# Stick-breaking layer: six projections as seven block products each, with the weight differences formed on GpSimd

**Profile.** The page is one execution under the profiler, slowest core; times in us unless marked ns, Lnnn a source line. Parts: engine busy times, 40 slices in busy tenths (PEclk is TensorE's granted clock), DMA queues, the critical chain, the costliest instruction groups (busy, mean ns, idle before and its releaser), DMA issues.

```text
span 1630.3 us, 25071 instructions
## 1 busy us (share of the span) xinstructions
PE 1554.6 (95%) x10678; PEld 1033.4 (63%) x10678; DVE 476.7 (29%) x928; ACT 264.3 (16%) x667; POOL 75.7 (5%) x138
## 2 busy tenths in 40 slices
PE   9998999999989999999999999899999999999999
PEld 7855655565555676465556555455888688758874
DVE  4951000000000313440000000001436788246642
ACT  1021000000000212210000000001232343321331
POOL 0000000000000000000000000000000532101220
PEclk9999999999999999999999999999999999999999
DMA  9789999999999962599999999999334233334420
GB/s 389 303 349 383 426 426 430 427 428 428 428 427 427 425 270 103 185 372 425 428 428 427 428 428 427 428 427 427 134 129 155 95 113 131 128 115 148 151 104 26
DMA packets 39813, 502.50 MB, mean 308 GB/s; under 512 B 4416, under 2 KB 4672, under 8 KB 7104
## 3 DMA queue, kind: packets, MB, share of 16 engines
q1 hardware_dynamic: 39744, 501.52, 74.7%
HBM read 500.45 MB, written 1.05 MB: 308 GB/s over the span
## 4 chain that ended last, share of the span: by engine, by line
PE 80%; DVE 7%; DMA 6%; SPq 3%; ACT 2%; issue 2%; another core or an unknown queue 0%; DVEq 0%; ACTq 0%
PE ps L965 14%; PE ps L990 12%; PE ps L1425 10%; PE ps L827 8%; PE ps L1054 6%; PE ps L859 6%; DMA apart<-in_expert_up 6%; PE ps L944 3%; PE ps L1013 3%; SPq L642 3%; DVE arena L2396 2%; PE ps L1382 2%; PE ps L1210 2%; PE ps L1231 2%; ACT arena L1870 1%
## 5 line engine op out<-in xcount | busy, mean ns | idle before, releaser
L965 PE MATMUL ps<-x_tok,tables_sb 128*128 128x256 f32 x1216 | 304.2, 393 | 0.0
L965 PEld LDWEIGHTS ps<-x_tok,tables_sb 128*128 128x128 f32 x1216 | 219.9, 190 | 103.7 <-issue 77.9
L990 PE MATMUL ps<-ring,arena 128*32 128x256 f32 x3056 | 183.5, 382 | 7.4 <-ACT arena L1870 5.9
L827 PE MATMUL ps<-spare,ring 128*128 128x256 f32 x768 | 167.1, 380 | 1.1 <-DVE spare L2273 1.1
L2512 DVE TENSOR_TENSOR arena<-arena,ps 128x128 f32<-128x128 f32 x64 | 18.4, 288 | 493.7 <-ACT arena L1875 493.7
L827 PEld LDWEIGHTS ps<-spare,ring 128*128 128x128 f32 x768 | 145.5, 190 | 21.5 <-DVE spare L2273 1.3
L990 PEld LDWEIGHTS ps<-ring,arena 128*32 128x32 f32 x3056 | 90.3, 109 | 92.7 <-issue 29.2
L1425 PE MATMUL ps<-ring 128*128 128x256 f32 x480 | 110.6, 383 | 0.0
L1054 PE MATMUL ps<-arena 128*32 128x512 f32 x768 | 92.3, 598 | 14.1 <-ACT arena L1870 14.1
L1425 PEld LDWEIGHTS ps<-ring 128*128 128x128 f32 x480 | 89.5, 190 | 16.7 <-issue 4.6
L859 PE MATMUL ps<-ring,arena 128*128 128x512 f32 x224 | 98.6, 595 | 1.1 <-DVE arena L2448 0.6
(11 more groups left out here) (312 smaller groups left out, 1511.0 us busy)
## 6 DMA issues: line engine op xcount, KB each, us to landing
ring<-in_expert_up SPq DMA_DIRECT2D x90, 2048.0 KB, 40.2
ring<-in_stream SPq DMA_DIRECT2D x43, 2048.0 KB, 8.5
arena<-in_expert_down SPq DMA_DIRECT2D x32, 2048.0 KB, 40.2
apart<-in_expert_up SPq DMA_DIRECT2D x16, 2048.0 KB, 43.6
arena<-in_expert_down SPq DMA_DIRECT2D x32, 1024.0 KB, 41.0
tables_sb<-in_expert_up SPq DMA_DIRECT2D x16, 2048.0 KB, 41.9
spare<-in_expert_down SPq DMA_DIRECT2D x16, 2048.0 KB, 40.2
ring<-in_expert_up SPq DMA_DIRECT2D x6, 1024.0 KB, 7.0
```

The costliest lines, as they stand in the source:

```text
L827: ins = pe.matmul(o, w[:, k, m * P:(m + 1) * P], xT[:, k, :], start=(k == 0), stop=(k == KT - 1))
L965: pe.matmul(ps[:, b, 0:TOK], ident, x[:, 0, 0:TOK], start=True, stop=True, skip_group_check=True)
L990: ins = pe.matmul(ps[q * SLOTS:(q + 1) * SLOTS, 4 + e % 2, 0:TOK] .rearrange("p (g n) -> p g n", g=2), xg[:, 4 * half + k, e * SLOTS:(e + ...
```

**Timings so far.**

| what | value |
|---|---|
| time, median of 3 (lowest, highest) | 1634.39 us (1631.82, 1635.96) |
| the profiled execution's own time, its span | 1632.03 us, 1630.3 us |
| busy in the span: PE, DVE, ACT, POOL | 1554.6, 476.7, 264.3, 75.7 us |
| mean granted TensorE clock | 0.996 |
| DMA busy tenths, slices 13 to 20 of 40 (40.8 us each) | 9 9 6 2 5 9 9 9 |
| GB/s in the same slices | 428 425 270 103 185 372 425 428 |

**Task.**

```python
def stick_breaking_attention(x, w_qkv, w_o):          # x: 256 x 1024
    qkv = jnp.einsum("bsd,de->bse", x, w_qkv)         # w_qkv: 1024 x 3072
    ...                                               # 16 heads of 64
    z = jnp.einsum("bhqd,bhkd->bhqk", qb, kb) * scale # scale = 1/8
    log_keep = jnp.where(causal, jax.nn.log_sigmoid(-z), 0.0)
    later = lax.cumsum(log_keep, axis=3, reverse=True) - log_keep
    a = jnp.where(causal, jnp.exp(jax.nn.log_sigmoid(z) + later), 0.0)
    outs.append(jnp.einsum("bhqk,bhkd->bhqd", a, vb))
    ...
    return jnp.einsum("bse,ed->bsd", o, w_o)
```

**Modification.** Each of the six chunks is a product of two 2 x 2 block matrices (256 tokens x 1024 by 1024 x 512). It is now formed by seven products of half-size blocks instead of eight. For this, four sums of blocks of x are formed once on VectorE (128 x 512 each), four differences of blocks of each weight chunk on GpSimd (128 x 1024 each, 24 in all, from the end of the norm on, six buffers), three results of each chunk are copied out by ScalarE (128 x 256), and four additions per chunk on VectorE put the blocks together. A q or k product is 8 matmuls with 128 moving columns, a v product 4 matmuls with 256. The scale 1/8 moves from the copy of q into the mask addition. The two chunks of the next layer for `TABLED` and `APART` are loaded after the last projection, since these places now hold the sums.

```diff
+            def stick_sums():
+                g = base[STICK]
+                if MOE0 in on:
+                    pool.wait_ge(chunk_done, g - QUAD_CHUNKS + APART + 1)
+                    pool.wait_ge(sem("x_half"), 2 * (STICK - first))
+                for n in range(4 * n_early):
+                    c, q = divmod(n, 4)
+                    w = slot8[slot(g + c)]
+                    if q == 0:
+                        arrive(pool, g + c)
+                    if n >= STICK_SUMS:
...
+                    w11, w12, w21, w22 = (w[:, 4 * a_:4 * a_ + 4, TOK * b_:TOK * b_ + TOK]
+                                          for a_ in range(2) for b_ in range(2))
+                    a_, b_ = ((w12, w11), (w22, sk_w_sum[(n - 1) % STICK_SUMS]), (w22, w12),
+                              (w21, sk_w_sum[(n - 2) % STICK_SUMS]))[q]
+                    pool.tensor_tensor(sk_w_sum[n % STICK_SUMS], a_, b_, ALU.subtract)\
+                        .then_inc(sem("w_sums"), 1)
...
+                def product(c, n):
...
+                    if n in (2, 3, 5):
+                        pe.wait_ge(sem("kept"), 3 * no + (2, 3, 5).index(n) + 1)
+                    if n in (1, 2, 4, 6):
+                        pe.wait_ge(sem("w_sums"), 4 * no + (1, 2, 4, 6).index(n) + 1)
+                    if n == 6:
+                        pe.wait_ge(sem("added"), 4 + 2 * no + 1)
...
+                    o, i, m, opens = (
+                        (ps[:, b, left], x1[:, low], w[:, low, left], True),
+                        (ps[:, b + 1, left], sk_x_sum[0], t1, True),
+                        (ps[:, b, left], sk_x_sum[1], t2, False),
+                        (ps[:, b + 1, left], sk_x_sum[2], w[:, high, right], False),
+                        (ps[:, b + 1, right], sk_x_sum[3], t3, True),
+                        (ps[:, b, right], x1[:, high], w[:, high, left], True),
+                        (ps[:, b + 1, right], x2[:, high], t4, False))[n]
+                    if c % 3 == 2:
+                        for k in range(4):
+                            ins = pe.matmul(o, i[:, k, :], m[:, k, :], start=(opens and k == 0),
+                                            stop=(k == 3), skip_group_check=True)
                     else:
...
+                        for h in range(2):
+                            for k in range(4):
+                                ins = pe.matmul(o[:, h * P:(h + 1) * P],
+                                                m[:, k, h * P:(h + 1) * P], i[:, k, :],
+                                                start=(opens and h == k == 0), stop=(k == 3),
+                                                skip_group_check=True)
+                    ins.then_inc(chunk_done if n == 6 else sem("product"), 1)
...
-                channels(g, 4)
-                wait_x(pe, STICK)
-                channels(g + 1, 6)
...
-                quarter(3, 0)
+                products(0, 0, 7)
+                products(1, 0, 7)
+                products(2, 0, 3)
+                z(0)
+                products(2, 3, 7)
+
+                products(3, 0, 2)
                 z(1)
                 later(0)
-                quarter(3, 1)
-                quarter(3, 2)
+                products(3, 2, 5)
                 mix(0)
 
-                quarter(3, 3)
+                products(3, 5, 7)
                 z(2)
                 later(1)
...
+                products(4, 0, 3)
                 mix(1)
...
+                def keep(c, n):
...
+                    act.activation(sk_kept[n], ps[:, b + (n == 1), 0:TOK], ACT.Copy)\
+                        .then_inc(sem("kept"), 1)
...
+                def beside(c):
...
+                    step.add(dve.tensor_tensor(sk_kept[1], sk_kept[1], ps[:, b + 1, TOK:], add))
+                    dve.tensor_tensor(sk_blocks(c)[1], sk_words(c, sk_kept[2]),
+                                      sk_words(c, ps[:, b + 1, 0:TOK]), add)\
+                        .then_inc(sem("added"), 1)
...
-                    order = (0, 1, 2, 3, 8, 4, "low", 10, "block", "high", 5, "head", 9)
+                    order = (0, 1, 2, 3, 6, 7, 8, 4, "low", 10, "block", "high", 5, "head", 9)
...
+                    elif j == TABLED and stage == MOE1 and STICK in on:
+                        sp.wait_ge(chunk_done, base[STICK] + 6)
```

More of the change, by code:

```diff
@@ L58 @@
 FREED_AT = (2, 3, 5)
+STICK_SUMS = 6
 IN_RING = RING
@@ L181, in build @@
     seq = {g: n for n, g in enumerate(in_ring)}
-    sevens = [base[stage] + n for stage, which in ((SSD, range(6, 15)), (MOBA, (0, 1, 2, 4, 5, 6)))
-              if stage in on for n in which]
+    late_sevens = [base[stage] + n
+                   for stage, which in ((SSD, range(6, 15)), (MOBA, (0, 1, 2, 4, 5, 6)))
+                   if stage in on for n in which]
+    sevens = [base[STICK] + n for n in range(6) if STICK in on] + late_sevens
     seven_no = {g: c for c, g in enumerate(sevens)}
+    n_early = len(sevens) - len(late_sevens)
+    early_added = 16 if n_early else 0
     late = min([base[stage] for stage in (SSD, MOBA) if stage in on], default=at)
@@ L387, in build, with sk_bank, sk_blocks, sk_words @@
         sk_a.append(r(2 * HEAD_COLS, "p (h c) -> p h c", h=2))
+        sk_x_sum = [con[:, EARLY + n * 512:EARLY + (n + 1) * 512]
+                    .rearrange("p (k t) -> p k t", k=4) for n in range(4)]
+        sk_w_sum = [(apart_w[:, n * D:(n + 1) * D] if n < 4 else
+                     con[:, EARLY + (n - 2) * D:EARLY + (n - 1) * D])
+                    .rearrange("p (k n) -> p k n", k=4) for n in range(STICK_SUMS)]
+        sk_kept = [root_w[:, n * TOK:(n + 1) * TOK] for n in range(3)]
+        def sk_bank(c):
+            return (4, 6, 4, 6, 6, 6)[c]
+        def sk_blocks(c):
+            kind, half = c % 3, c // 3
+            if kind == 2:
+                o = sk_v[:, :, half * 512:half * 512 + 512]
+                return o[:, 0, 0:TOK], o[:, 0, TOK:], o[:, 1, 0:TOK], o[:, 1, TOK:]
+            m = KT * kind + 4 * half
+            return (sk_qk[:, m:m + 2, 0:P], sk_qk[:, m + 2:m + 4, 0:P],
+                    sk_qk[:, m:m + 2, P:], sk_qk[:, m + 2:m + 4, P:])
+        def sk_words(c, words):
+            return words if c % 3 == 2 else words.rearrange("p (m t) -> p m t", m=2)
         xa = arena[:, 0:16 * TOK].rearrange("p (m t) -> p m t", m=16)
@@ L433, in build @@
         junk = at_qkT.rearrange("p k t -> p (k t)").rearrange("p (t c) -> p t c", t=2)
-        if sevens:
+        if late_sevens:
             free = [slots[(seq[late] + LATE_RING + n) % RING] for n in range(3)]
@@ L456, in x_sums_no @@
         def x_sums_no(g):
-            return (0, 7, 17)[x_sums_set(g)]
+            return (0, 7, 17)[x_sums_set(g)] + early_added
         def added_no(g):
-            return seven_no[g] + 5 + 4 * x_sums_set(g)
+            return seven_no[g] - n_early + early_added + 5 + 4 * x_sums_set(g)
         def proj_no(g):
@@ L701, in _ @@
                             late_tables(sk_tables, LATE_STICK)
-                            for j in (TABLED, APART):
-                                held(j, expert_chunk(1, 0, j))
                         elif stage == SSD and n == 0:
@@ L769, in sums_by_parity @@
                 even, odd = xT_parity[:, :, 0, :], xT_parity[:, :, 1, :]
-                pool.wait_ge(sem("product"), 6 * 2 + 5)
-                pool.wait_ge(sem("added"), 7)
+                pool.wait_ge(sem("product"), 6 * (n_early + 2) + 5)
+                pool.wait_ge(sem("added"), 7 + early_added)
                 for n, (a_, b_, op) in enumerate(((odd[:, low], odd[:, high], ALU.add),
@@ L776, in sums_by_parity @@
                     if n in (1, 2):
-                        pool.wait_ge(sem("added"), 7 + n)
+                        pool.wait_ge(sem("added"), 7 + early_added + n)
                     pool.tensor_tensor(x_sum[n], a_, b_, op).then_inc(sem("added"), 1)
+            def stick_sums():
[9 more added lines that the diff above has]
+                    if n >= STICK_SUMS:
+                        c6, q6 = divmod(n - STICK_SUMS, 4)
+                        if q6 == 3:
+                            pool.wait_ge(chunk_done, g + c6 + 1)
+                        else:
+                            pool.wait_ge(sem("product"), 6 * c6 + FREED_AT[q6])
+                    if q in (1, 3):
+                        pool.wait_ge(sem("w_sums"), n if q == 1 else n - 1)
+                    w11, w12, w21, w22 = (w[:, 4 * a_:4 * a_ + 4, TOK * b_:TOK * b_ + TOK]
[4 more added lines that the diff above has]
+                        .then_inc(sem("w_sums"), 1)
             pool.wait_ge(const_in, 32)
             for stage in on:
+                if stage == STICK:
+                    stick_sums()
                 gains = C("qk4") if stage == SSD else C("qk5")
@@ L1201, in stick_breaking @@
                 wait_T("x2")
-                def quarter(c, q):
-                    if q == 0:
-                        pe.wait_ge(sem("sk_taken"), 2 if c == 3 else c)
-                        arrive(pe, g + c)
```

(165 more changed lines are left out.)

**After the run.** The kernel needs nearly the same time, 0.32% more.

The changed kernel took 1638.26 us (median of 16 runs, 1634.02 to 1640.28) against 1632.53 us for the kernel before on the same chip (median of 16 runs). The ratio is 1.0032, interval 1.0025 to 1.0039: slower by 4.1 to 6.4 us. The forecast was 1629 us, with a gain as the likeliest outcome.

What follows compares the result with a forecast made beforehand. TensorE was taken to bound the changed layer, with the DMA-bound expert layer shifting along. About 7 us gained on TensorE, less 1 to 2 us of waits, gave 1629 us, range 1624 to 1636.

Steps and rivals of the forecast that it cites:

- a gain of 7 us on TensorE: Projections of the changed layer: 3.4 us less for both v chunks, 4 us less for four q or k chunks.
- 1 to 2 us of new waits: In the rounds: ScalarE copies and VectorE additions per chunk, in fixed order, were to cost TensorE 1 to 2 us.
- 11.1 us a chunk against 13: GpSimd's weight differences, about 2.8 us each, starting three us before the projections, should keep ahead of TensorE's chunks.
- The slower way it named: GpSimd over 13 us a chunk beside VectorE, six stalls of about 2 us, 1639 us; slower by over 0.3%: 0.14.
- TensorE sets the pace: In the changed layer TensorE runs almost without a gap from the first projection, largest listed idle time 0.86 us.
- 13.1 was forecast: A q or k chunk as 112 records of 128 columns: 13.1 us instead of 14.1, 1.0 us less.
- 0.117 was forecast: TensorE's records of 128 columns: 0.117 us each, against 0.221 us for 256 columns; halving columns does not halve a record.
- 12.4 forecast: A v chunk's seven products as 56 records of 256 columns: 12.4 us instead of 14.1, 1.7 us less.
- Putting off the two loads was free: The two delayed loads fall after the last projection, where DMA is half idle, and should cost nothing.

**Why the prediction was wrong.**

It foretold 1629 us (1624 to 1636), from a gain of 7 us on TensorE less 1 to 2 us of new waits. Measured were 1638.26 us, 5.2 us above the kernel before by the ratio 1.0032.

**The main cause.** From the end of the norm on GpSimd subtracts weight blocks in instructions of 128x1024, 2.35 us each. VectorE's instructions with both inputs in SBUF wait until the running one is over. The four sums of x took 2.7 us each instead of 0.69, two products with the gain 3.3 instead of 1.22. TensorE, whose seven products need those sums and the additions behind them, stood 8.4 us in the first chunk and then ran 5.9 us at half its clock, which cost 2.3 us. The first two chunks took 37.1 us instead of 27.7. With GpSimd's differences cut to 16 of their 1024 columns, so that most of each was left out, the sums were back at 0.69 us, the waits gone, and the time 1627.0 us. With the full work cut into pieces of 128x256 one sum took 0.69 us, the other three 1.1 to 1.2, and the kernel 1627.4 us, ratio to the kernel before 0.9969.

**The step that failed: 1 to 2 us for new waits.** The prediction compared GpSimd with TensorE, 11.1 us a chunk against 13, concluded that GpSimd should keep ahead, and looked for waits in the rounds, the later stretch in which pairs of heads are handled. GpSimd did keep ahead: a difference took 2.35 us alone, 9.4 us a chunk, and TensorE never waited for GpSimd in the changed kernel. The rounds got no new wait either. What the prediction put at nothing was VectorE beside GpSimd in the first chunk: each engine's instructions were costed alone and laid side by side, when those with two SBUF inputs on VectorE and the differences on GpSimd took turns. In place of 1 to 2 us the waits were 8.4 us. The lowered clock added 2.3 us, and some 1.3 us came on top because each product ahead of a wait ran to its end before the next could start (2.05 us instead of 1.79). The 14 shorter products of these two chunks won back only 2.7 us.

**The slower way it named had the wrong engine.** It feared GpSimd slowed by VectorE to over 13 us a chunk, two us of stall for each of six chunks, 1639 us. The time was close by luck, as the mechanism was another. GpSimd was slowed, to 12.1 us for the four differences of chunk 1, but VectorE was the one that TensorE waited for, and the stall came in one chunk only, where VectorE has four sums and the gain products to do between the norm and the first addition. From 592 us to the end of the layer TensorE had no new wait.

**What held.** TensorE sets the pace from the third chunk on, and the projections got shorter by less than an eighth in q and k: 12.5 us a chunk instead of 13.9, where 13.1 was forecast. Halving the columns did nearly halve a record, 0.112 us where 0.117 was forecast. The v chunks took 12.3 and 12.4 us against 12.4 forecast. So the gain itself was a little larger than forecast: without the waits, with GpSimd's differences cut to 16 columns, the layer was 8.5 us shorter (133.7 us against 142.2). Chunks 2 to 5 gave back 5.9 us, in the changed kernel and with the first two chunks projected plainly (1628.3 us). Putting off the two loads was free as far as could be measured: alone in the kernel before it gave 0.9999 (0.9988 to 1.0010).

**What stays open.** Between the layer's 3.4 us and the measured 5.2 us lies a rest. The one profile of the changed kernel shows 1.7 us lost to a fall of TensorE's clock in the fifth layer, which all kernels with block products in the stick-breaking layer show and the two without do not. Its cause was not isolated.

**What to carry to other kernels.**

Before work goes to GpSimd "beside" VectorE, list VectorE's instructions in that stretch that read two SBUF operands, and charge each with the rest of a GpSimd instruction: here 2 us on an instruction of 0.69. If such work has to overlap a chain that TensorE waits for, cut it into short instructions, or start it when the chain is done. Pieces of a quarter turned 5 us lost into 5 us won; with the differences begun only behind VectorE's work on x, and the first two chunks projected plainly, the sums took 0.69 us. And the long wait on TensorE was paid twice, by the idle time and by the clock behind it (5.75 us and 2.3 us), while the waits of 0.6 to 0.7 us before it left the clock at 1.00.

**What was not expected of the hardware.**

A GpSimd instruction of 128x1024 held up a VectorE instruction with two SBUF inputs for its whole rest, and was held up in turn (2.35 us alone, 2.8 us when a 0.69 us sum came between, 3.3 us beside a 1.22 us product). VectorE with one PSUM operand ran at its own 1.2 us beside the same GpSimd work. A float32 record of 128 moving columns with a new weight block each time took 0.112 us, little over half of the 0.217 us of 256 columns (27.73 us for 128 records in the kernel before), so seven products of halved blocks took 12.5 us, where seven eighths of 13.9 us would be 12.1.
